# Ten expert slots instead of nine, other split products, early semaphore raises and an early ScalarE table

## The chip, the core and the metric

The kernel runs on one core of a Trainium2 chip. Its engines are TensorE (PE, matrix products; PEld are its weight loads), VectorE (DVE), ScalarE (ACT), GpSimd (POOL) and SyncE (SP, which here issues the DMAs). The metric is the device time of one execution in microseconds. The kernel before took 2484.46 us, the median of three runs (2478.58, 2484.46 and 2484.59); the execution that was profiled took 2483.02 us, of which 2481.2 us lie between its first and its last instruction.

## The reference

Two models run one after the other on 256 tokens of 1024 channels, in float32. The first has a mixer, an attention over 256 memory rows, and a layer of 32 experts; the second has four layers, each an attention of one of three kinds and a gated feed-forward.

```python
def moe_ffn(h, w_router, b_router, w_gate_up, b_gate_up, w_down, b_down):   # first model, last part
    logits = (hf @ w_router).astype(jnp.float32) + b_router.astype(jnp.float32)
    top_v, top_i = lax.top_k(logits, TOP_K)          # 4 of 32 experts for each token
    top_w = jax.nn.softmax(top_v, axis=-1)
...
        gu = xb @ w_gate_up[e] + b_gate_up[e]        # 1024 -> 2048
        gate = jnp.minimum(gu[:, :D_EXPERT], SWIGLU_LIMIT)
        up = jnp.clip(gu[:, D_EXPERT:], -SWIGLU_LIMIT, SWIGLU_LIMIT)
        glu = gate * jax.nn.sigmoid(SWIGLU_ALPHA * gate)
        return ((up + 1.0) * glu) @ w_down[e] + b_down[e]   # 1024 -> 1024

def swiglu(h, w_gu, w_out):                          # second model, in each of four layers
    gu = h @ w_gu                                    # 1024 -> 2 * 2816
    return (jax.nn.silu(gu[..., :FFN_DIM]) * gu[..., FFN_DIM:]) @ w_out
```

## The kernel before

Each engine has a program of its own, written out stage by stage (`stage(pe=..., act=..., dve=..., sp=...)`); semaphores order the engines among each other. A tensor of activations lies as 128 partitions x 8 blocks of 256 tokens.

**Weights outside the experts** come in units of 1 MB (28 in `pre` for the first model, the rest in `post` for the second) into a ring of four places. ScalarE rounds a unit to float32r (`w_hi`), VectorE takes the rest (`w_lo`), and PE makes three products of 128x128 weights and 128x256 activations for each block: high x high, low x high, high x low. At the program's beginning `first_act` (L2264) waits for the parameters and three constants; ScalarE's first work is the rounding of the first activations (L511), in front of which its table is loaded, then the first half unit (L2395).

**The experts** are 32 items or a few more (one for each expert, and one for each 64 tokens over the first 64), here 32. An item has six units of 2 MB: four of gate and up columns (`wgu`), two of down rows (`wdn`). `slots` (L2754) are nine places of 16 KB per partition in memory that earlier and later stages use for other things; unit n goes to place n mod 9. SP loads the first nine ahead, each as soon as its place is free (`moe_sp`, L2796), and every further one when PE has raised `moe_used` for the unit nine before it. The items 1 to 18 stand in a loop of six rounds of three items (`TRIPLES`), three items being two turns of the nine places; from item 19 (`TAIL`) on a loop over single items uses six places that stay the same. The work tiles of an item (`xg`, `sel`, `hid`, `ys`, `g_s` and others) lie in the columns 16 to 31 of `big`, in units of 256 columns (`area`). Because the tail's places count on from another value than the loop's, `moe_dve` (L3107) raises 14 semaphores by a constant first (L3108 to L3117), after the router's logits and before the choice of the four experts.

**The feed-forward** of a layer of the second model has 22 units of gate and up (`next_unit`, L2084; q counts them) and 11 of down rows. Of a unit h = 0 is the gate, h = 1 the up part, k the 8 blocks. `CUTS` (L2082) names products (q, h, k) whose first matmul is written as two of 128 columns instead of one of 256. Units q = 0 to 3 and the last two are written out; q = 4 to 19 are a loop of four pairs that runs twice.

Of the kernel before, what the change touches and what calls it, by code (L numbers as in the profile page):

```python
# [10 lines left out]
ACT = mybir.ActivationFunctionType  # L11
# [3 lines left out]
S = 256  # L15
P = 128
KB = D // P
NT = S // P
# [5 lines left out]
CAP = 64  # L24
# [6 lines left out]
SR = 2  # L31
UW = 2048
UNITS = 6
MSLOTS = 9
TRIPLES = 6
MASKED = -1e30


# [113 lines left out]
def program(nc, x, mem, consts, dft, params, pre, post, router, bgu, bdown, wgu, wdn, out):  # L152
    ctx = ExitStack()
    with ctx:
# [14 lines left out]
        spare = sb("spare", [P, 2 * UW])  # L169
# [25 lines left out]
        root = sb("root", [P, S])  # L195
        rstd = sb("rstd", [P, S])
        eps1 = sb("eps1", [P, 1])
# [28 lines left out]
        def area(at, n):  # L226
            return big[:, at * 256:(at + n) * 256]
# [5 lines left out]
        s_eps = sem("eps_set")  # L233
# [3 lines left out]
        moe_in = [sem(f"moe_in{i}") for i in range(MSLOTS)]  # L237
        moe_used = sem("moe_unit_used")
# [17 lines left out]
        s_sc, s_max, s_exp, s_prob, s_tr, s_pt, s_pv, s_o = (sem("att_" + n) for n in ("scores", "max", "exp", "prob", "turned", "probt", "pv", "out"))  # L256
# [166 lines left out]
        class Link:  # L423

            n = 0
# [203 lines left out]
        flat = prob[:, :, :].rearrange("p a n -> p (a n)")  # L629
# [102 lines left out]
        att_count = dict(sc=0, mx=0, exp=0, prob=0, tr=0, pt=0, pv=0, o=0)  # L732
# [1296 lines left out]
        def ffn_stage(l, hand, gain, eps):  # L2029
# [49 lines left out]

                return (t0 + 1 + h) % 2  # L2080

            CUTS = ((1, 1, KB // 2), (3, 0, 1)) if l == 1 else ((1, 1, 1),)  # L2082

            def next_unit(pe, u, q, i):  # L2084

# [172 lines left out]
        def first_dve(dve):  # L2258
            dve.memset(eps1[:, :], EPS1).then_inc(s_eps, 1)
            dve.memset(eps2[:, :], EPS2).then_inc(s_eps, 1)  # L2260
            dve.memset(eps12[:, :], EPS1 * EPS2).then_inc(s_eps, 1)
            dve.wait_ge(s_par, 16)

        def first_act(act):  # L2264
            act.wait_ge(s_par, 16)
            act.wait_ge(s_eps, 3)
        stage(act=first_act, dve=first_dve)


# [265 lines left out]
        ox_hi, ox_lo = rounded("x_out", 40, 56, False)  # L2535
        s_xqs, s_xor = sem("cross_q_scale"), sem("cross_out_rounded")

        def cross_stage(hand):


# [3 lines left out]
            b0 = dict(att_count)  # L2544
            for key in att_count:
                att_count[key] += HEADS
            scale = 256 ** -0.5
            q_scale, q_neg = sa[:, 48:50], sa[:, 50:52]
            MAX, NEG, SUM, INV = range(4)
# [168 lines left out]

        hm = area(64, 8).rearrange("p (k n) -> p k n", n=S)
        h2 = area(48, 8).rearrange("p (t n) -> p t n", t=NT)  # L2720
        gu_s = [area(16 + b, 1) for b in range(2)]
        hid = area(18, 2).rearrange("p (k n) -> p k n", n=CAP)
        xg = area(20, 2).rearrange("p (k n) -> p k n", n=CAP)
        ys = area(22, 2)
        selt = area(24, 1)
        rows_s = area(57, 2)
        sel = area(25, 1)[:, 0:NT * CAP].rearrange("p (t n) -> p t n", t=NT)
        selw = area(26, 1).rearrange("p (t n) -> p t n", t=NT)
        g_s, u_s, sg, gs = (area(27 + k, 1).rearrange("p (b n) -> p b n", b=2) for k in range(4))
        gt = area(31, 1)  # L2730
        POS, GATE = 32 * 256, 33 * 256
        pos_l, gate_l = (big[:, at:at + 256].rearrange("p (t l n) -> p t l n", t=NT, l=LEVELS) for at in (POS, GATE))
        own_bias = big[:, 34 * 256:34 * 256 + 2 * KB]
# [16 lines left out]
        ring01, ring23 = (ring[:, r:r + 2, :].rearrange("p r n -> p (r n)") for r in (0, 2))  # L2750
        at_whi, at_wlo, at_ht = (nc.alloc_sbuf_tensor_at(f"moe_w{k}", [P, 2 * UW], F32, offset=at)[:, :] for k, at in enumerate((w_hi_at, w_lo_at, ht_at)))
        at_hid = nc.alloc_sbuf_tensor_at("moe_w3", [P, 2 * UW], F32, offset=hid_at - UNIT)[:, :]
        at_hm = nc.alloc_sbuf_tensor_at("moe_w4", [P, 2 * UW], F32, offset=big_at + 64 * 1024)[:, :]
        slots = [area(0, 16), at_hid, spare[:, :], ring01, ring23, at_whi, at_wlo, at_ht, at_hm]  # L2754
        GU_SLOTS = 4

        s_bgu, s_rtr, s_bdn = (sem("moe_" + n + "_loaded") for n in ("gate_bias", "router", "down_bias"))
# [9 lines left out]
        PER = UNITS  # L2767


        TAIL = 3 * TRIPLES + 1  # L2770

        def place(i, l):

            return (PER * i + l) % MSLOTS

        AHEAD = {place(TAIL, l): 16 * (TAIL - (PER * TAIL + l) // MSLOTS) for l in range(PER)}

        def in_triple(t, j, l):

            n = PER * j + l  # L2780
            return t * (3 * PER // MSLOTS * 16) + (16 * (n // MSLOTS + 1) + AHEAD.get(n % MSLOTS, 0))

        def in_tail(i, l):

# [4 lines left out]
        def load_unit(sp, e, l, at):  # L2789
            src = wgu[e, l] if l < GU_SLOTS else wdn[e, l - GU_SLOTS]  # L2790
            sp.dma_start(slots[at], src.rearrange("a p n -> (a p) n")).then_inc(moe_in[at], 16)

        def load(sp, n):
            load_unit(sp, slice(n // PER, n // PER + 1), n % PER, n % MSLOTS)

        def moe_sp(sp):  # L2796
            for n in (2, 1):
                load(sp, n)
            sp.wait_ge(pre_done, N_PRE - 4)
            sp.dma_start(bgu_s, bgu).then_inc(s_bgu, 16)  # L2800
            sp.dma_start(rtr_s[:, :], router).then_inc(s_rtr, 16)
            for n in (0, 7):
                load(sp, n)
            sp.wait_ge(pre_lo, 2 * (N_PRE - 2))
            load(sp, 3)
            sp.wait_ge(pre_lo, 2 * N_PRE)
            load(sp, 4)
            sp.wait_ge(pre_done, N_PRE)
            load(sp, 5)
            load(sp, 6)  # L2810
            sp.wait_ge(s_lg, 1)
            load(sp, 8)
            sp.dma_start(bdn_s[:, :], bdown).then_inc(s_bdn, 16)
            for n in range(MSLOTS, 2 * PER):
                sp.wait_ge(moe_used, PER + n - MSLOTS + 1)
                load(sp, n)
            with sp.Fori(0, TRIPLES) as t:
                for j in range(3):
                    for l in range(PER):
                        n = PER * (2 + j) + l  # L2820
                        sp.wait_ge(moe_used, t * (3 * PER) + (PER + n - MSLOTS + 1))
                        load_unit(sp, bass.ds(t * 3 + (2 + j), 1), l, n % MSLOTS)
# [79 lines left out]
        def moe_pe(pe):  # L2902
# [140 lines left out]
            with pe.Fori(0, TRIPLES) as t:  # L3043
                for j in range(1, 4):
                    item(t * 3 + j, lambda l, j=j: (place(j, l), in_triple(t, j, l)))
# [59 lines left out]
            item(end, last=True)  # L3105

        def moe_dve(dve):  # L3107
            dve.sem_inc(moe_used, PER)  # L3108
            for at in AHEAD:
                dve.sem_inc(moe_in[at], AHEAD[at])  # L3110
            dve.sem_inc(m_gue, 2)
            dve.sem_inc(m_u, 2)
            dve.sem_inc(m_th, 2)
            dve.sem_inc(m_gs, 2)
            dve.sem_inc(m_ys, 1)
            dve.sem_inc(m_add, 4)
            dve.sem_inc(m_scat, 4)  # L3117
            for t_ in range(NT):
                ins = dve.max(top8[:, t_, :], logit[:, t_, :])
            link(ins, dve)  # L3120
# [354 lines left out]
```

## Time and profile before

| what | value |
|---|---|
| median of three runs | 2484.46 us |
| profiled execution, whole | 2483.02 us |
| its span (first to last instruction) | 2481.2 us |
| PE busy (matmuls) | 2425.2 us, 98% |
| PE weight loads | 1978.1 us, 80% |
| DVE busy | 1434.4 us, 58% |
| ACT busy | 1048.1 us, 42% |
| DMA moved | 676.19 MB, mean 273 GB/s |

The kernel's stages follow each other in time: the first model up to the experts, the 32 items of the experts (line L3084, which each item runs once, starts first at 231.1 us and last at 1107.3 us), and the second model's four layers. A busy share over the whole span therefore says little; what bounds a stage is read from a window of that stage. Matmuls are pipelined, so that PE's busy time is not time at its peak: two stretches that are both 100% busy can differ in how far apart the products start.

### The profile page before, as it was taken

How to read it: one execution, taken by the hardware profiler on the slowest of the kernel's cores; microseconds unless marked ns; L12 is line 12 of the kernel's file. 1: busy time of each engine (PE TensorE's matmuls, PEld its weight loads, DVE VectorE, ACT ScalarE, POOL GpSimd, SP SyncE). 2: the span in 40 equal slices, each digit the busy share in tenths (PEclk: the TensorE clock that was granted, in tenths of full speed). 3: DMA queues.
4: the chain of work that ended last, by engine and by line, in shares of the span. 5: the costliest groups of instructions: out<-in, count | busy, mean ns of one | idle time of the engine just before them, and what ended most of it. 6: DMA issues, size and time to landing. Idle time of an engine off the chain costs nothing.

```text
span 2481.2 us, 49721 instructions
## 1 busy us (share of the span) xinstructions
PE 2425.2 (98%) x19512; PEld 1978.1 (80%) x19512; DVE 1434.4 (58%) x2911; ACT 1048.1 (42%) x1850; POOL 0.2 (0%) x4
## 2 busy tenths in 40 slices
PE   8999999999999999999999999999999999999998
PEld 7997555555555555558999988999999999999998
DVE  6763333333332323328876687667777676688766
ACT  5452222222222222216754466445454554467544
POOL 0000000000000000000000000000000000000000
PEclk9999999999999999999999999999999999999999
DMA  7476999999999999996355542555655355544553
GB/s 277 157 283 279 428 431 431 431 431 431 432 432 431 431 431 432 431 431 250 132 196 193 187 156 88 187 187 187 218 183 170 130 199 197 190 165 162 203 188 102
DMA packets 71332, 676.19 MB, mean 273 GB/s; under 512 B 8480, under 2 KB 8736, under 8 KB 15648
## 3 DMA queue, kind: packets, MB, share of 16 engines
q1 hardware_dynamic: 71200, 674.33, 69.7%
q8 instruction: 96, 1.57, 0.2%
q14 instruction: 36, 0.29, 0.0%
HBM read 662.76 MB, written 1.05 MB: 268 GB/s over the span
## 4 chain that ended last, share of the span: by engine, by line
PE 79%; DMA 14%; ACT 3%; DVE 3%; issue 1%; SPq 0%; DVEq 0%; ACTq 0%
DMA moe_w<-wdn 12%; PE bank L2968 11%; PE bank_pair L2986 7%; PE bank_pair L323 7%; PE bank_pair L324 7%; PE bank_pair L325 7%; PE bank_pair L2104 6%; PE bank_pair L2105 6%; PE bank_pair L2106 6%; PE bank L323 4%; PE bank L325 4%; PE bank L324 4%; PE bank L2951 1%; PE bank_pair L2975 1%; DMA ring<-post 1%
## 5 line engine op out<-in xcount | busy, mean ns | idle before, releaser
L288 ACT ACTIVATE w_hi<-ring 128x1024 fp32r<-128x1024 f32 (+1 forms) x486 | 496.1, 1051 | 442.3 <-PE bank_pair L2106 204.6
L295 DVE TENSOR_TENSOR w_lo<-ring,w_hi 128x1024 fp32r<-128x1024 f32 (+1 forms) x488 | 581.8, 1217 | 159.2 <-ACT w_hi L288 158.7
L2104 PE MATMUL bank_pair<-ht,w_hi 128*128 128x256 f32 x1349 | 373.9, 278 | 0.2 <-DVE big L2179 0.2
L2105 PE MATMUL bank_pair<-ht,w_lo 128*128 128x256 f32 x1344 | 372.8, 277 | 0.0
L2106 PE MATMUL bank_pair<-ht,w_hi 128*128 128x256 f32 x1344 | 372.5, 277 | 0.0
L2968 PE MATMUL bank<-moe_w,big 128*64 128x256 f32 x2432 | 274.7, 381 | 0.0
L3183 DVE TENSOR_SCALAR big<-bank_pair,big 128x64 f32<-128x64 f32 x256 | 60.9, 280 | 339.0 <-PE bank_pair L2975 339.0
L2106 PEld LDWEIGHTS bank_pair<-ht,w_hi 128*128 128x128 f32 x1344 | 253.6, 189 | 0.0
L2104 PEld LDWEIGHTS bank_pair<-ht,w_hi 128*128 128x128 f32 x1349 | 253.0, 188 | 0.8 <-issue 0.3
L2105 PEld LDWEIGHTS bank_pair<-ht,w_lo 128*128 128x128 f32 x1344 | 252.3, 188 | 0.1
L2968 PEld LDWEIGHTS bank<-moe_w,big 128*64 128x64 f32 x2432 | 170.1, 137 | 92.2 <-issue 7.3
L3065 ACT ACTIVATE big<-bank 128x256 f32<-128x256 f32 x128 | 49.0, 383 | 409.1 <-PE bank L2968 409.1
L323 PE MATMUL bank_pair<-ht,w_hi 128*128 128x256 f32 x773 | 219.0, 284 | 0.6 <-DVE w_lo L295 0.3
L324 PE MATMUL bank_pair<-ht,w_hi 128*128 128x256 f32 x768 | 213.8, 278 | 0.0
L325 PE MATMUL bank_pair<-ht,w_lo 128*128 128x256 f32 x768 | 213.6, 278 | 0.0
L325 PE MATMUL bank<-hid_hi,w_lo 128*128 128x256 f32 x704 | 195.2, 277 | 0.0
L323 PE MATMUL bank<-hid_hi,w_hi 128*128 128x256 f32 x704 | 195.2, 277 | 0.0
L324 PE MATMUL bank<-hid_lo,w_hi 128*128 128x256 f32 x704 | 195.2, 277 | 0.0
L3215 DVE TENSOR_TENSOR xt<-xt,bank 128x512 f32<-128x512 f32 x66 | 42.4, 684 | 229.7 <-PE bank L3034 229.7
L2986 PE MATMUL bank_pair<-moe_w,big 128*64 128x512 f32 x608 | 143.7, 600 | 10.7 <-DMA moe_w<-wdn 10.7
L323 PEld LDWEIGHTS bank_pair<-ht,w_hi 128*128 128x128 f32 x773 | 145.4, 189 | 5.0 <-issue 3.0
L324 PEld LDWEIGHTS bank_pair<-ht,w_hi 128*128 128x128 f32 x768 | 144.4, 188 | 0.8 <-issue 0.7
(429 smaller groups left out, 4620.9 us busy)
## 6 DMA issues: line engine op xcount, KB each, us to landing
ring<-post SPq DMA_DIRECT2D x213, 1024.0 KB, 4.8
moe_w<-wgu SPq DMA_DIRECT2D x76, 2048.0 KB, 24.3
moe_w<-wdn SPq DMA_DIRECT2D x38, 2048.0 KB, 24.6
big<-wgu SPq DMA_DIRECT2D x26, 2048.0 KB, 25.2
ring<-wgu SPq DMA_DIRECT2D x19, 2048.0 KB, 21.1
spare<-wdn SPq DMA_DIRECT2D x19, 2048.0 KB, 24.4
ring<-pre SPq DMA_DIRECT2D x27, 1024.0 KB, 4.8
spare<-wgu SPq DMA_DIRECT2D x7, 2048.0 KB, 22.3
```

The source lines that it names most:

```text
L288: act.activation(w_hi[:, u % SR, cs], ring[:, u % R, cs], ACT.Copy).then_inc(ph.hi, 1)
L295: dve.tensor_tensor(w_lo[:, u % SR, cs], ring[:, u % R, cs], f32(w_hi[:, u % SR, cs]), ALU.subtract).then_inc(ph.lo, 1)
L323: pe.matmul(out[:, cs], wh, xh[:, cs], start=start and k == k0, stop=False, **kw)
L324: pe.matmul(out, wh, xl, start=False, stop=False, **kw)
L325: mm = pe.matmul(out, wl, xh, start=False, stop=stop and k == k1 - 1, **kw)
L2104: pe.matmul(o[:, c0:c1], wh[:, k, cs], ht[:, k, c0:c1], start=(k == 0), stop=False, skip_group_check=True)
L2105: pe.matmul(o, wl[:, k, cs], ht[:, k, :], start=False, stop=False, skip_group_check=True)
L2106: mm = pe.matmul(o, wh[:, k, cs], hl[:, k, :], start=False, stop=(k == KB - 1), skip_group_check=True)
L2968: mm = pe.matmul(bank[2 + f % 2][CAP * half:CAP * half + CAP, 0:S], xg[:, k, :], w[:, k, half, :], start=(k == 0), stop=(k == KB - 1))
L2986: mm = pe.matmul(bank[7][CAP * half:CAP * half + CAP, :], hid[:, 2 * m + k2, :], w[:, 2 * (m % 2) + k2, half, :], start=(m == 0 and k2 == ...
L3065: act.activation(gu_s[f % 2], bank[2 + f % 2][:, 0:S], ACT.Copy).then_inc(m_gue, 1)
L3183: ins = dve.tensor_scalar(g_s[:, f % 2, c_ * CAP:(c_ + 1) * CAP], bank[4 + f % 2][:, c_ * P:c_ * P + CAP], own_bias[:, 2 * f + c_:2 * f + ...
```

## The change

It has five parts: a tenth place for expert units in the columns 16 to 31 of `big`, with an early load for it, and the work tiles moved out of there; a loop of five rounds of five items instead of six of three (five items are three turns of ten places), so that the tail begins at item 26; the raises of semaphores moved to the program's beginning; a small activation in front of ScalarE's first waits; and other places for the products written as two.

```diff
-MSLOTS = 9
-TRIPLES = 6
+MSLOTS = 10
+ROUND = 5
+ROUNDS = 5
...
-            CUTS = ((1, 1, KB // 2), (3, 0, 1)) if l == 1 else ((1, 1, 1),)
+            CUTS = ((3, 0, 1), (3, 0, 3), (4, 0, 2)) if l == 1 else ((1, 1, 1), (2, 0, 2))
...
             dve.memset(eps12[:, :], EPS1 * EPS2).then_inc(s_eps, 1)
+            dve.sem_inc(moe_used, PER)
+            for at in AHEAD:
+                dve.sem_inc(moe_in[at], AHEAD[at])
+            dve.sem_inc(m_gue, 2)
...
+            dve.sem_inc(m_scat, 4)
             dve.wait_ge(s_par, 16)
 
         def first_act(act):
+            act.wait_ge(s_eps, 3)
+            act.activation(small[:, 62:63], eps1[:, 0:1], ACT.Copy)
             act.wait_ge(s_par, 16)
-            act.wait_ge(s_eps, 3)
...
-        gu_s = [area(16 + b, 1) for b in range(2)]
-        hid = area(18, 2).rearrange("p (k n) -> p k n", n=CAP)
-        xg = area(20, 2).rearrange("p (k n) -> p k n", n=CAP)
+        gu_s = [area(42 + b, 1) for b in range(2)]
+        hid = area(59, 2).rearrange("p (k n) -> p k n", n=CAP)
+        xg = area(44, 2).rearrange("p (k n) -> p k n", n=CAP)
...
-        slots = [area(0, 16), at_hid, spare[:, :], ring01, ring23, at_whi, at_wlo, at_ht, at_hm]
+        slots = [area(0, 16), at_hid, spare[:, :], ring01, ring23, at_whi, at_wlo, at_ht, at_hm, area(16, 16)]
...
-        TAIL = 3 * TRIPLES + 1
+        TAIL = ROUND * ROUNDS + 1
...
             load(sp, 4)
+            sp.wait_ge(s_pv, cross_heads[0])
+            load(sp, 9)
             sp.wait_ge(pre_done, N_PRE)
...
-            with sp.Fori(0, TRIPLES) as t:
-                for j in range(3):
+            with sp.Fori(0, ROUNDS) as t:
+                for j in range(ROUND):
...
         def moe_dve(dve):
-            dve.sem_inc(moe_used, PER)
-            for at in AHEAD:
-                dve.sem_inc(moe_in[at], AHEAD[at])
-            dve.sem_inc(m_gue, 2)
...
-            dve.sem_inc(m_scat, 4)
```

`cross_heads[0]` is the count that `s_pv` has when PE has multiplied the last head of the attention over the memory rows by its values, which lie in the columns that the tenth place takes.

ScalarE at the program's beginning, before (ht is the rounded activation, w_hi the rounded weights):

```order
L3362 UNCONDITIONAL_BRANCH [waits barrier_Pool_Activation_PE_DVE_SP_release]
L511 ACT_TABLE_LOAD [waits x_loaded,eps_set]
L511 ACTIVATE ht<-xt,par 128x256 [waits par_loaded]
...
L2395 ACTIVATE w_hi<-ring 128x1024 [waits first_half_unit_loaded]
L511 ACTIVATE ht<-xt,par 128x256 [waits x_rest_loaded]
```

The same place of the changed kernel:

```order
L3369 UNCONDITIONAL_BRANCH [waits barrier_Pool_Activation_PE_DVE_SP_release]
L2277 ACT_TABLE_LOAD
L2277 ACTIVATE small<-eps 128x1 [waits eps_set]
L512 ACTIVATE ht<-xt,par 128x256 [waits x_loaded,par_loaded]
...
L2407 ACTIVATE w_hi<-ring 128x1024 [waits first_half_unit_loaded]
L512 ACTIVATE ht<-xt,par 128x256 [waits x_rest_loaded]
```

The table's load stood behind the wait for the activations and now stands ahead of it, behind no wait at all.

SP's loads of the first expert units, before (ring holds the places 3 and 4, big and moe_w others; att_pv counts the heads' products with the values):

```order
L2791 DMA ring<-wgu 128x4096 [waits pre_unit_split]
L2791 DMA ring<-wdn 128x4096 [waits pre_unit_split]
L2791 DMA moe_w_58<-wdn 128x4096 [waits pre_unit_done]
L2791 DMA moe_w_59<-wgu 128x4096
L2791 DMA moe_w_62<-wgu 128x4096 [waits entry_logits]
L2813 DMA big<-bdown 128x256
L2791 DMA big<-wgu 128x4096 [waits moe_unit_used]
```

And of the changed kernel:

```order
L2806 DMA ring<-wgu 128x4096 [waits pre_unit_split]
L2806 DMA ring<-wdn 128x4096 [waits pre_unit_split]
L2806 DMA big<-wgu 128x4096 [waits att_pv]
L2806 DMA moe_w_58<-wdn 128x4096 [waits pre_unit_done]
L2806 DMA moe_w_59<-wgu 128x4096
L2806 DMA moe_w_62<-wgu 128x4096 [waits entry_logits]
L2830 DMA big<-bdown 128x256
L2806 DMA big<-wdn 128x4096 [waits moe_unit_used]
```

One load that needs no used unit is new, third in this piece; behind it nothing has changed its place.

PE in the feed-forward of layer l = 1, around the split product (3, 0, 1), before:

```order
L2106 MATMUL bank_pair<-ht,w_hi 128x256
L2104 MATMUL bank_pair<-ht,w_hi 128x128 x2
L2105 MATMUL bank_pair<-ht,w_lo 128x256
L2106 MATMUL bank_pair<-ht,w_hi 128x256
L2104 MATMUL bank_pair<-ht,w_hi 128x256
```

And in the changed kernel:

```order
L2107 MATMUL bank_pair<-ht,w_hi 128x256
L2105 MATMUL bank_pair<-ht,w_hi 128x128 x2
L2106 MATMUL bank_pair<-ht,w_lo 128x256
L2107 MATMUL bank_pair<-ht,w_hi 128x256
L2105 MATMUL bank_pair<-ht,w_hi 128x256
L2106 MATMUL bank_pair<-ht,w_lo 128x256
L2107 MATMUL bank_pair<-ht,w_hi 128x256
L2105 MATMUL bank_pair<-ht,w_hi 128x128 x2
```

The same split stays, and a second one follows it two blocks later.

## Rows read from the trace of the kernel before

**Rows 1.** The page's DMA issues: tiles, count, KB each, us to landing.
```profile
moe_w<-wgu SPq DMA_DIRECT2D x76, 2048.0 KB, 24.3
```

**Rows 2.** Windows of the expert stage: length, busy time of PE, PEld, DVE, ACT, POOL, PEclk, DMA share, GB/s.
```profile
255.00:745.00 490.00, 486.35 (x3512) 259.93 (x3510) 163.81 (x589) 112.34 (x248) 0.00 (x0) 1.00 1.01 431
755.00:1100.00 345.00, 325.73 (x2332) 179.18 (x2330) 109.50 (x393) 74.87 (x166) 0.00 (x0) 1.00 1.01 431
```

**Rows 3.** Line L3084, once in each item: duration in ns, first and last start.
```profile
L3084 ACT ACTIVATE big<-bank x19: 383/383/383, 231.1 to 729.2; 128x256 f32<-128x256 f32 x19
L3084 ACT ACTIVATE big<-bank x14: 383/383/383, 729.2 to 1107.3; 128x256 f32<-128x256 f32 x14
```

**Rows 4.** PE's waits from 755 to 1100 us: total, times, longest.
```profile
PE bank_pair L2986 <- DMA moe_w<-wdn: 9.9, 12, 0.9
PE bank L2968 <- DMA big<-wgu: 7.0, 12, 0.6
```

**Rows 5.** Windows in front of the expert stream, columns as in rows 2.
```profile
187.00:199.00 12.00, 10.87 (x93) 10.47 (x92) 7.34 (x10) 5.24 (x7) 0.00 (x0) 1.00 0.04 16
...
206.00:209.00 3.00, 3.00 (x30) 3.00 (x28) 0.69 (x2) 0.01 (x1) 0.00 (x0) 1.00 0.01 5
...
225.00:228.00 3.00, 3.00 (x30) 2.01 (x28) 0.17 (x1) 1.17 (x3) 0.00 (x0) 1.00 0.12 43
```

**Rows 6.** SP's timeline, issues of expert units: start, us, instruction.
```profile
198.28 0.33 SPq L2791 DMA_DIRECT2D ring<-wdn  x1
208.26 0.33 SPq L2791 DMA_DIRECT2D moe_w<-wdn  x1
...
227.18 0.33 SPq L2791 DMA_DIRECT2D big<-wgu  x1
```

**Rows 7.** Line L2583, the heads' products with the values: first and last start.
```profile
L2583 PE MATMUL bank<-big x32: 377/379/483, 164.3 to 186.6; 128*128 128x256 f32 x32
```

**Rows 8.** Timelines of ACT, DVE and PE at the program's beginning.
```profile
5.42 1.28 ACT L511 ACT_TABLE_LOAD   x1 [5.42 <-DMA xt<-xin]
6.72 1.71 ACT L511 ACTIVATE ht<-xt,par 128x256 fp32r<-128x256 f32 x4
8.33 1.04 ACT L2395 ACTIVATE w_hi<-ring 128x1024 fp32r<-128x1024 f32 x1
...
7.37 1.67 DVE L527 SCALAR_TENSOR_TENSOR ht<-xt,par,ht 128x256 fp32r<-128x256 f32 x4 [6.46 <-ACT ht L511]
...
10.68 0.58 PE L469 MATMUL bank_pair<-w_hi,ht 128*128 128x256 f32 x1 [10.68 <-DVE w_lo L295]
```

**Rows 9.** Timelines of DVE and PE between the logits and the experts' places.
```profile
213.08 0.41 DVE L2896 SCALAR_TENSOR_TENSOR big<-bank_pair,diff_small,par 128x32 f32<-128x32 f32 x2
214.85 0.29 DVE L3119 MAX8 big<-big 128x8 f32<-128x32 f32 x2 [1.36 <-issue]
...
216.92 0.41 PE L2911 MATMUL bank_pair<-big,con 128*128 128x32 f32 x2 [0.83 <-DVE big L3130]
```

**Rows 10.** Windows of the four feed-forwards (layers 1, 0, 2, 3), PE alone: length, busy, count.
```profile
1551.60:1719.80 168.20, 168.20 (x1431) 1.00 0.55 186
1255.60:1425.00 169.40, 169.40 (x1497) 1.00 0.56 193
2003.00:2172.90 169.90, 169.90 (x1502) 1.00 0.57 192
2298.90:2468.80 169.90, 169.90 (x1501) 1.00 0.49 168
```

**Rows 11.** PE's timeline at a split product of layer 0 and of layer 1.
```profile
1254.40 0.33 PE L2104 MATMUL bank_pair<-ht,w_hi 128*128 128x128 f32 x2
...
1254.86 0.28 PE L2104 MATMUL bank_pair<-ht,w_hi 128*128 128x256 f32 x1
...
1550.65 0.34 PE L2104 MATMUL bank_pair<-ht,w_hi 128*128 128x128 f32 x2
...
1551.11 0.28 PE L2104 MATMUL bank_pair<-ht,w_hi 128*128 128x256 f32 x1
```

More of the change, by code:

```diff
@@ L2261, in first_dve @@
             dve.memset(eps12[:, :], EPS1 * EPS2).then_inc(s_eps, 1)
+            dve.sem_inc(moe_used, PER)
+            for at in AHEAD:
+                dve.sem_inc(moe_in[at], AHEAD[at])
+            dve.sem_inc(m_gue, 2)
+            dve.sem_inc(m_u, 2)
+            dve.sem_inc(m_th, 2)
+            dve.sem_inc(m_gs, 2)
+            dve.sem_inc(m_ys, 1)
+            dve.sem_inc(m_add, 4)
+            dve.sem_inc(m_scat, 4)
             dve.wait_ge(s_par, 16)
         def first_act(act):
+            act.wait_ge(s_eps, 3)
+            act.activation(small[:, 62:63], eps1[:, 0:1], ACT.Copy)
             act.wait_ge(s_par, 16)
-            act.wait_ge(s_eps, 3)
         stage(act=first_act, dve=first_dve)
@@ L2536, in program @@
         s_xqs, s_xor = sem("cross_q_scale"), sem("cross_out_rounded")
+        cross_heads = []
         def cross_stage(hand):
@@ L2546, in cross_stage @@
                 att_count[key] += HEADS
+            cross_heads.append(att_count["pv"])
             scale = 256 ** -0.5
@@ L2720, in program @@
         h2 = area(48, 8).rearrange("p (t n) -> p t n", t=NT)
-        gu_s = [area(16 + b, 1) for b in range(2)]
-        hid = area(18, 2).rearrange("p (k n) -> p k n", n=CAP)
-        xg = area(20, 2).rearrange("p (k n) -> p k n", n=CAP)
-        ys = area(22, 2)
-        selt = area(24, 1)
+        gu_s = [area(42 + b, 1) for b in range(2)]
+        hid = area(59, 2).rearrange("p (k n) -> p k n", n=CAP)
+        xg = area(44, 2).rearrange("p (k n) -> p k n", n=CAP)
+        ys = area(61, 2)
+        selt = area(63, 1)
         rows_s = area(57, 2)
[L2727 to L2730, printed above, removed]
+        sel = area(46, 1)[:, 0:NT * CAP].rearrange("p (t n) -> p t n", t=NT)
+        selw = ssq[:, :].rearrange("p (t n) -> p t n", t=NT)
+        g_s, u_s, sg, gs = (a.rearrange("p (b n) -> p b n", b=2) for a in (flat[:, 2048:2048 + S], flat[:, 2048 + S:2048 + 2 * S], root[:, :], rstd[:, :]))
+        gt = area(36, 1)
         POS, GATE = 32 * 256, 33 * 256
@@ L2776, in program, with in_round @@
         AHEAD = {place(TAIL, l): 16 * (TAIL - (PER * TAIL + l) // MSLOTS) for l in range(PER)}
-        def in_triple(t, j, l):
+        def in_round(t, j, l):
             n = PER * j + l
-            return t * (3 * PER // MSLOTS * 16) + (16 * (n // MSLOTS + 1) + AHEAD.get(n % MSLOTS, 0))
+            return t * (ROUND * PER // MSLOTS * 16) + (16 * (n // MSLOTS + 1) + AHEAD.get(n % MSLOTS, 0))
         def in_tail(i, l):
@@ L2816, in moe_sp @@
                 load(sp, n)
-            with sp.Fori(0, TRIPLES) as t:
-                for j in range(3):
+            with sp.Fori(0, ROUNDS) as t:
+                for j in range(ROUND):
                     for l in range(PER):
                         n = PER * (2 + j) + l
-                        sp.wait_ge(moe_used, t * (3 * PER) + (PER + n - MSLOTS + 1))
-                        load_unit(sp, bass.ds(t * 3 + (2 + j), 1), l, n % MSLOTS)
+                        sp.wait_ge(moe_used, t * (ROUND * PER) + (PER + n - MSLOTS + 1))
+                        load_unit(sp, bass.ds(t * ROUND + (2 + j), 1), l, n % MSLOTS)
             sp.wait_ge(s_il, 3)
@@ L3042, in moe_pe @@
             item(0, lambda l: (place(0, l), 16 + AHEAD.get(place(0, l), 0)), first=True)
-            with pe.Fori(0, TRIPLES) as t:
-                for j in range(1, 4):
-                    item(t * 3 + j, lambda l, j=j: (place(j, l), in_triple(t, j, l)))
+            with pe.Fori(0, ROUNDS) as t:
+                for j in range(1, ROUND + 1):
+                    item(t * ROUND + j, lambda l, j=j: (place(j, l), in_round(t, j, l)))
             pe.wait_ge(s_il, 3)
@@ L3107, in moe_dve @@
         def moe_dve(dve):
-            dve.sem_inc(moe_used, PER)
-            for at in AHEAD:
-                dve.sem_inc(moe_in[at], AHEAD[at])
-            dve.sem_inc(m_gue, 2)
[L3112 to L3116, printed above, removed]
-            dve.sem_inc(m_scat, 4)
             for t_ in range(NT):
```

## The prediction

> **What bounds the kernel now.** I read the windows first, since the shares over the whole span mix stages, then in each stage what the waiting engine waits for.
>
> In the expert stage two windows differ [rows 2]. Up to 745 us PE is busy 486.35 of 490 us, afterwards 325.73 of 345; the DMA moves 431 GB/s in both, a share of 1.01, so it has nothing left. The items show the same [rows 3]: the first 18 distances are (729.2 - 231.1) / 18 = 27.67 us, the next 13 are (1107.3 - 729.2) / 13 = 29.08. A unit is 2048 KB [rows 1], 2.097 MB, at 431 GB/s 4.87 us, and six of them 29.2 us. So PE could do an item in 27.7 us, lives on the nine units loaded ahead until these are used up at about 730 us, and is then paced by the DMA; what it waits for there are landings of expert units [rows 4]. The stage ends when the last unit has landed: start of the uninterrupted stream (227.18 us, the first load that needs a used unit [rows 6]) plus the units not yet loaded. PE's reserve is 31 x 27.67 = 858 against 876 us from the first item to the last, 18 us.
>
> In front of that stream the DMA is nearly idle: a share of 0.04, 0.01 and 0.12 in three windows [rows 5].
>
> In the feed-forwards PE never pauses, yet its products don't start equally far apart [rows 10]: 169.40 / 1497 = 113.2 ns in layer 0, 113.1 and 113.2 in layers 2 and 3, but 168.20 / 1431 = 117.5 in layer 1. The granted clock is 1.00 in all four, the full one of 2.4 GHz, and the products are the same; the stretch keeps its distance from beginning to end. I take it as two rhythms of weight load and matmul, of which a stretch keeps the one that it fell into after its last disturbance.
>
> The rest are short chains: at the beginning PE waits for VectorE, and through it for ScalarE, until 10.68 us [rows 8]; between router and experts PE waits for the choice of experts [rows 9].
>
> **The change part by part.**
>
> *Tenth place.* The new load waits for the last product with the values, done at 186.6 us [rows 7], but stands behind the load issued at 198.28, so it goes out at about 198.7. One unit behind the other takes 2 x 4.87 us, until some 209 with the start of the first; the next loads go out at 208.26 [rows 6], behind an idle stretch that this fills [rows 5]. The three units of this group and the small bias are then done no later than before, by about 225, and the first load for a used unit at 227.18 finds a free queue. Behind the new wait stand only these loads, which wait for a later event anyway. So one unit less is left for the stream: -4.87 us. Bounds: 0, if the early load delays something, to -4.87. The 18 us reserve isn't used up.
>
> *Rounds of five and the tail.* The same items and units. From item 26 instead of 19 on, six places serve. The window of 755 to 1100 us lies in the old tail and moves its 431 GB/s with six. 0.
>
> *Work tiles elsewhere.* Same shapes and counts, other addresses. The trace doesn't show what an address costs. An item on PE may grow by 29.08 - 27.67 = 1.4 us before it beats the DMA; up to that it is hidden: 0, bounded by losing what the tenth place gives.
>
> *Semaphore raises.* 14 of them stand in the 1.36 us that VectorE spends in front of MAX8 [rows 9], about 0.09 us each. At the beginning they take the same 1.3 us after 0.9 us, where VectorE stands idle until 7.37 us [rows 8]: 0 there. At the router VectorE's chain comes 1.3 us earlier; PE waited 0.83 us between its filler products and L2911, and a weight load and start overlap with these, so it gains between 0.83 and 1.3: -1.0.
>
> *ScalarE's table.* The load of 1.28 us begins when the activations land, at 5.42 us [rows 8]. Without it rounding starts at 5.4 and ends at about 7.1; then ScalarE needs the first half unit. That landed before 8.33, at which ScalarE took it without a pause; being issued right behind the first activations, 512 KB each, it should land 1.2 to 1.9 us after them (at 431 or 277 GB/s), at 6.6 to 7.3. So -1.28 to -1.0, and PE's start moves from 10.68 to about 9.5: -1.2. I find no wait of PE for weights between 14 and 100 us, so this stays; through the router it moves the start of the stream as well.
>
> The Trainium skill says (ScalarE: Activation LUTs, What ACT_TABLE_LOAD costs) that a switch costs about 1.28 us of load and about 1.38 of drain, 2.66 in all. By it the sum would be 1.4 us lower. The trace doesn't agree: the next ACTIVATE starts at 6.72, 0.02 us after the load's end [rows 8].
>
> It also says (DMA: Bandwidth & Descriptors, Where 436 GB/s comes from) that reads from HBM are held to about 358 GB/s for a core. By it a unit, and the tenth place, would be worth 5.9 us, an estimate from that page. The trace has 431 [rows 2].
>
> *Split products.* A split costs PE one more start: from the split's start to that of the product three later it takes 1254.86 - 1254.40 = 0.46 us [rows 11] where three distances of 113 ns make 0.34, so 0.12 us. Executed are 5 now and 10 afterwards (two in each of three layers; in layer 1 two, and one in the loop that runs twice): +0.6 us. The effect is on the rhythm. Of the last splits of the four layers three were followed by the short one and one, at 1550.65, by the long one [rows 10, 11]. In layer 1 it will be followed by a second after two blocks, a third in the next pair and once more in the loop; each is a new chance, and I expect the short rhythm. It saves 1431 x (117.54 - 113.16) ns = 6.3 us; bounds 0 and -6.3. In the other layers the new split falls into a stretch that has the short rhythm already; the trace has no split in such a stretch. Bounds 0, and a fall into the long one: some 1500 products x 4.38 ns = 6.6 us a layer. I take 0, nearest to three of four.
>
> **Sum**, against the profiled execution's 2483.02 us (span 2481.2): -4.9 - 1.0 - 1.2 - 6.3 + 0.6 = -12.8, which gives 2470.2. The median of the runs lies 1.4 us above that execution. Half of it added: 2471 us.
>
> **Rivals.**
>
> *The long rhythm stays in layer 1* (or comes in one other layer): one term of 6.3 is gone, 2477 us. For it: the split at (3, 0, 1), which stays, is the one that was followed by the long rhythm. Against: three further splits. One of the three runs of before is 6 us shorter than the others, as this term would be; so one execution may not be like another.
>
> *The new split breaks the short rhythm in layers 0, 2 and 3.* The three stretches ahead of it are equal, so one outcome would hold in all: 3 x 6.6 = 19.8 us, 2491 us, slower than before. It decides at the second or third product behind (2, 0, 2): distances that stay at 118 ns. For it: one in four [rows 10]. Against: three in four. With the long rhythm in layer 1 too it would be 2497.
>
> *The tenth place brings nothing*, because its load pushes the units behind it past the point where they are needed, or because PE's item reaches 29.1 us at the new addresses: 2476 us. Against: the idle stretches [rows 5] and 1.4 us of slack an item.
>
> *The early pieces are swallowed*: a late half unit takes the 1.2 us, another wait the 1.0: 2473 us.
>
> **How the numbers follow.** The forecast with the swallowed pieces (2467 to 2474) gets 0.53, the long rhythm once 0.17, no gain from the tenth place 0.10, the broken rhythm 0.12, two of these at once (about 2482) 0.05, less than 2467 0.03. A measurement of this kernel can tell about 0.3%, 7.5 us: faster means under 2477.0, slower over 2491.9. Faster: 0.53, 0.03, 0.06 of the 0.10 (2476 lies close to the bound) and 0.06 of the 0.17, in all 0.68. Slower: half of the broken rhythm, 0.06. The same: 0.26. The range 2465 to 2482 leaves out the broken rhythm and the low end, some 0.15; the likeliest case's own range is 2467 to 2474.
>
> **What would show it.** Right: ScalarE's table load before 3 us and PE's first product at about 9.5; MAX8 directly behind the logits; ten loads ahead of the first used unit, and that at about 225 us; the items at 27.7 us for three or four longer than before, and the last at about 1100; four feed-forwards at 113 ns. Wrong: a distance of 117.5 ns in any of them, a DMA share under 1 between 250 and 1090 us, items over 28 us in the first half, or a first wait of PE for a landing earlier than at 730 us.

## The result and the profile after

The changed kernel took 2482.96 us (median of 19 runs, 2480.09 to 2486.41), the kernel before beside it 2478.81 us (19 runs, 2476.01 to 2484.89): a ratio of 1.0014, 95% interval 1.0007 to 1.002. The forecast was 2471 us, faster. The profiled execution of the changed kernel took 2483.70 us (span 2481.8), 0.7 more than that of before; the two are unlike in where they spend it.

Line L3101 is L3084 of before [rows 3]; the items of the experts in the changed kernel (duration in ns, first and last start):

```profile
L3101 ACT ACTIVATE big<-bank x32: 384/384/384, 229.5 to 1113.8; 128x256 f32<-128x256 f32 x32
...
L3101 ACT ACTIVATE big<-bank x2: 384/384/384, 368.4 to 403.4; 128x256 f32<-128x256 f32 x2
...
L3101 ACT ACTIVATE big<-bank x2: 384/384/384, 403.4 to 431.0; 128x256 f32<-128x256 f32 x2
```

From the first item to the last it takes 884.3 us instead of 876.2. Most distances are 27.6 us, as in the first part of before; but four, behind the items 5, 10, 15 and 20 (the first item is item 0), are 35.0, 33.7, 35.1 and 33.8 us. They are the places where PE's loop of five items jumps back to its beginning. PE's waits from 225 to 1120 us show the same from PE's side: none for a landing any more [rows 4], instead four that the profile puts down to "issue", a wait for nothing that it knows:

```profile
PE bank L2985 <- issue: 18.2, 4, 4.8
PE bank L3051 <- ACT big L3114: 6.0, 30, 0.2
```

The first of them in PE's timeline (start, us, instruction), and the windows around it (length, busy time of PE, PEld, DVE, ACT, POOL, PEclk, DMA share, GB/s):

```profile
386.49 1.13 PE L3051 MATMUL bank<-big 64*128 64x256 f32 x8 [0.20 <-ACT big L3114]
387.43 1.06 PE L3051 MATMUL bank_pair<-big 64*128 64x256 f32 x8
393.25 3.26 PE L2985 MATMUL bank<-moe_w,big 128*64 128x256 f32 x14 [4.76 <-issue]
```

```profile
384.00:388.60 4.60, 4.29 (x28) 2.33 (x24) 0.97 (x2) 2.66 (x4) 0.00 (x0) 1.00 1.01 435
388.60:393.20 4.60, 0.00 (x0) 0.00 (x0) 1.59 (x4) 0.00 (x0) 0.00 (x0) 0.82 1.00 424
393.20:399.00 5.80, 5.75 (x30) 3.41 (x32) 0.00 (x0) 0.00 (x0) 0.00 (x0) 0.56 1.01 427
399.00:405.00 6.00, 6.00 (x56) 3.83 (x54) 1.42 (x6) 1.43 (x4) 0.00 (x0) 1.00 1.01 434
```

PE stands for 4.76 us, and when it starts again its granted clock is 0.56 on average over 5.8 us, mostly the lower level of 1.2 GHz: 30 products there, 56 in the next 6.0. The branch at the loop's end (L3060) lasts 6203, 5714, 6099 and 5899 ns; the five branches of before that jump back (L3043) last 208 to 228. The four long distances hold 137.6 - 4 x 27.63 = 27.1 us more, of which 18.2 are the stall and the rest the lower clock. And 31 x 27.63 + 0.8 + 27.1 = 884.4: PE alone now sets the stage, where the DMA did.

The page's DMA queues show what comes along with it. q8 fetches the engines' programs, in pages of 16 KB (before: 96 packets, 1.57 MB):

```profile
q8 instruction: 139, 2.28, 0.3%
```

These are 43 pages more, and the window 255 to 1100 us holds them all: 49 there, 6 before. From one jump to the next (532.1 to 676.3 us) q8 moves ten:

```profile
q8 instruction: 10, 0.16, 0.4%
```

One of them falls into each of the four jumps. In the kernel before, the turn of three items from 333 to 416 us moves none.

The rest went as told or nearly so. ScalarE's table now loads at 0.72 us, and its rounding starts at 5.10, but the first half unit is there only at 7.85 (L2407; ACT and PE, start and us), so PE's first product comes 0.46 us earlier [rows 8], not 1.2:

```profile
0.72 1.28 ACT L2277 ACT_TABLE_LOAD   x1 [0.72 <-PEq L3472]
...
5.10 1.71 ACT L512 ACTIVATE ht<-xt,par 128x256 fp32r<-128x256 f32 x4 [2.89 <-DMA xt<-xin]
...
7.85 1.06 ACT L2407 ACTIVATE w_hi<-ring 128x1024 fp32r<-128x1024 f32 x1 [1.04 <-DMA ring<-pre]
...
10.22 0.58 PE L470 MATMUL bank_pair<-w_hi,ht 128*128 128x256 f32 x1 [10.22 <-DVE w_lo L296]
```

At the router MAX8 follows the logits at once, and PE's fillers run on into L2928 without a wait [rows 9]:

```profile
212.57 0.41 DVE L2913 SCALAR_TENSOR_TENSOR big<-bank_pair,diff_small,par 128x32 f32<-128x32 f32 x2
213.01 0.29 DVE L3126 MAX8 big<-big 128x8 f32<-128x32 f32 x2
```

```profile
212.83 2.75 PE L2924 MATMUL bank_pair<-con 128*128 128x256 f32 x12
215.42 0.30 PE L2928 MATMUL bank_pair<-big,con 128*128 128x32 f32 x2
```

The tenth load goes out at 198.15 us, fills the gap at 206 to 209, and the first load of a used unit, at 225.56 instead of 227.18 [rows 6], finds a queue that is just running empty (the unit ahead of it lands at 226.82) [rows 5]:

```profile
206.00:209.00 3.00, 3.00 (x30) 3.00 (x28) 1.20 (x3) 0.51 (x1) 0.00 (x0) 1.00 1.02 431
225.00:228.00 3.00, 3.00 (x32) 1.99 (x30) 0.00 (x0) 0.38 (x1) 0.00 (x0) 1.00 0.71 162
...
965.00:975.00 10.00, 9.80 (x86) 6.55 (x84) 2.56 (x5) 3.05 (x5) 0.00 (x0) 1.00 0.73 300
```

The last of these rows is new: where the tail over six places begins, the DMA loses some 3 us, 10 x (431 - 300) / 431. And all four feed-forwards (same windows as [rows 10], PE, PEclk, DMA) now run at 113 ns:

```profile
1551.60:1719.80 168.20, 167.27 (x1473) 1.00 0.54 192
1255.60:1425.00 169.40, 169.40 (x1495) 1.00 0.54 192
2003.00:2172.90 169.90, 169.90 (x1501) 1.00 0.54 192
2298.90:2468.80 169.90, 169.90 (x1501) 1.00 0.48 168
```

From the last item's L3101 to the end it takes 1368.0 us, in the profiled execution of before 1373.9.

### The profile page after: what moved, and what is told of

It reads as the page before. It is cut to its first block, busy times and chain, and to the rows that moved or that the text cites. A ratio compares the mean times of both kernels' runs of the same rounds, so it can differ in the third digit from the quotient of the medians.

```text
span 2481.8 us, 49674 instructions
## 1 busy us (share of the span) xinstructions
PE 2428.5 (98%) x19517; PEld 1972.0 (79%) x19517; DVE 1434.0 (58%) x2911; ACT 1049.0 (42%) x1851; POOL 0.2 (0%) x4
## 3 DMA queue, kind: packets, MB, share of 16 engines
q8 instruction: 139, 2.28, 0.3%
## 4 chain that ended last, share of the span: by engine, by line
PE 93%; ACT 3%; DVE 2%; issue 2%; DMA 0%; SPq 0%; DVEq 0%; ACTq 0%
PE bank L2985 19%; PE bank_pair L3003 9%; PE bank_pair L324 7%; PE bank_pair L325 7%; PE bank_pair L326 7%; PE bank_pair L2105 6%; PE bank_pair L2106 6%; PE bank_pair L2107 6%; PE bank L324 4%; PE bank L326 4%; PE bank L325 4%; PE bank L2968 2%; PE bank_pair L2992 2%; PE bank L3051 1%; PE bank_pair L3051 1%
## 5 line engine op out<-in xcount | busy, mean ns | idle before, releaser
L2105 PE MATMUL bank_pair<-ht,w_hi 128*128 128x256 f32 (+1 forms) x1354 | 372.8, 277 | 0.1
L2107 PE MATMUL bank_pair<-ht,w_hi 128*128 128x256 f32 x1344 | 371.2, 276 | 0.0
L2985 PE MATMUL bank<-moe_w,big 128*64 128x256 f32 x2208 | 259.2, 391 | 18.2 <-issue 18.2
L3190 DVE TENSOR_SCALAR prob<-bank_pair,big 128x64 f32<-128x64 f32 x256 | 60.9, 279 | 345.1 <-PE bank_pair L2992 345.1
L2106 PEld LDWEIGHTS bank_pair<-ht,w_lo 128*128 128x128 f32 x1344 | 252.4, 188 | 0.1
L2985 PEld LDWEIGHTS bank<-moe_w,big 128*64 128x64 f32 x2208 | 158.5, 140 | 106.4 <-issue 34.2
L324 PE MATMUL bank_pair<-ht,w_hi 128*128 128x256 f32 x773 | 219.5, 285 | 0.4 <-DVE w_lo L296 0.3
L325 PE MATMUL bank_pair<-ht,w_hi 128*128 128x256 f32 x768 | 214.3, 279 | 0.0
L326 PEld LDWEIGHTS bank_pair<-ht,w_lo 128*128 128x128 f32 x768 | 144.8, 189 | 0.0
```

The source lines that it names most:

```text
L324: pe.matmul(out[:, cs], wh, xh[:, cs], start=start and k == k0, stop=False, **kw)
L325: pe.matmul(out, wh, xl, start=False, stop=False, **kw)
L326: mm = pe.matmul(out, wl, xh, start=False, stop=stop and k == k1 - 1, **kw)
L2105: pe.matmul(o[:, c0:c1], wh[:, k, cs], ht[:, k, c0:c1], start=(k == 0), stop=False, skip_group_check=True)
L2106: pe.matmul(o, wl[:, k, cs], ht[:, k, :], start=False, stop=False, skip_group_check=True)
L2107: mm = pe.matmul(o, wh[:, k, cs], hl[:, k, :], start=False, stop=(k == KB - 1), skip_group_check=True)
```

## The experiments

My theory: PE holds a limited stretch of its program. Built, an item is 416 PE instructions; the loop's body was 1248 with three items and is now 2080 with five (the traces count 1251 and 2085 executed in a turn). Too long to be held whole, it is fetched anew at each jump back. The Trainium skill (Runtime: NRT & Kernel Launch, Instruction fetch mechanics) says that PE holds 128 KiB, 2048 instructions, filled in blocks of 16 KiB, and that a taken branch to code outside a window of two blocks has to wait for a block. The trace agrees in the size of the packets (2.28 MB in 139) and in the stall; it doesn't agree with a window of two blocks, 512 instructions, since the loop of 1248 jumps back in 0.2 us. The rivals: the ten places themselves, or the moved work tiles, make PE wait at each turn of the places.

**PE's rounds written out.**

```diff
-            with pe.Fori(0, ROUNDS) as t:
+            for t in range(ROUNDS):
```

> The changed kernel with PE's 25 items of the rounds written out one behind the other, no loop over rounds; SP's loop stays, the ten places stay. Theory (code): the loop body of five items is too long for what PE holds of its program, so each of the four jumps back waits for code, 4.55 us without a product and 6.1 to 7.5 us longer between two items with the lower granted clock behind it, 27.1 us in all, against a reserve of some 18. Then all distances of items are 27.63 until the reserve is used, the waits put down to issue (18.2) are gone, and the last item starts at 229.5 + 873 = about 1102 instead of 1113.8 (182 units of 4.87 us from 225.6 on, and 1.7 us for some 45 pages of code more): 2471 to 2472 us. Rival (places): the ten places or the moved tiles make PE wait at each third turn of the places; then the four distances of 34 to 35 us stay and the time is 2483.

2480.35 us, ratio 1.0004 (0.9994 to 1.0014). No branch among the 25 items, no wait put down to issue, distances of 27.6 until the reserve is used:

```profile
L3101 ACT ACTIVATE big<-bank x32: 383/383/383, 230.4 to 1108.8; 128x256 f32<-128x256 f32 x32
```

The jump is the cause of the stalls; ten places and moved tiles stay, and PE doesn't wait for them. But the last item starts at 1108.8, not at 1102: of the 11.8 us that were to come back from 1113.8, 5.0 did. The forecast of 2471 to 2472 missed by 8 us: something else takes what the tenth place gives.

**Nine places, the rest of the change kept.**

```diff
-MSLOTS = 10
-ROUND = 5
-ROUNDS = 5
+MSLOTS = 9
+ROUND = 3
+ROUNDS = 6
...
-            sp.wait_ge(s_pv, cross_heads[0])
-            load(sp, 9)
```

> The changed kernel with nine places and six rounds of three items as before, without the tenth place's load; moved work tiles, early raises, early table and the new splits stay. Theory (code): no stall, items of 27.63 us, then 29.2, last item at about 1107.3 - 1.6 = 1105.7; time 2478.8 - 1.6 = 2477, a little less where layer 1 had the long distance (2475 to 2477). Rival (moved tiles): work tiles at their new addresses hold PE up, and the time stays near 2483.

2478.19 us, ratio 0.9997 (0.9987 to 1.0007); items from 228.8 to 1105.9 with the old distances. So the moved tiles cost nothing in the experts' stage. The forecast of 2475 to 2477 missed by 1.2 us; behind the experts this trace takes 1371.2 us, the longest of all with 113 ns in layer 1, and why is open.

**The tenth place filled once.** Units 0 to 9 have a place each, every later unit n goes to (n - 1) mod 9; three written items, then rounds of three.

> The changed kernel with the tenth place filled once, with the tenth unit, and never again: all further units go round nine places, so that a round is three items again and PE's loop body is short. Items 1 to 3 are written out, the rounds hold the items 4 to 18. Theory (code): the gain of the tenth place shows in full, since the stream still has one unit less: no stall, last item at about 1105.7 - 4.9 = 1100.8, time 2477 - 4.9 = 2472. Rival (places): the tenth place pushes loads that are needed, or brings nothing; then 2477 and a last item at 1105.7.

2477.07 us, ratio 0.999 (0.9979 to 1.0001); no stall, but the last item at 1108.7, not 1100.8, and 5 us over the forecast. Two rows tell why (columns as above):

```profile
210.00:217.00 7.00, 7.00 (x26) 6.01 (x26) 2.43 (x13) 4.50 (x8) 0.00 (x0) 0.56 0.99 414
...
270.00:300.00 30.00, 29.80 (x212) 15.45 (x210) 10.76 (x40) 6.70 (x15) 0.00 (x0) 1.00 0.96 380
```

In this execution the granted clock fell at the router, to 0.56 over 7 us, and the first expert product came at 224.7 us instead of 221.2 with nine places. And from 270 to 300 us the DMA moves 380 instead of 431 GB/s, 3.5 us lost: the tenth unit's place isn't given back, so that soon after the start no place is free (this reason is argued from the code).

**A body of six items with nine places** (the kernel before with `TRIPLES = 8`, and PE's rounds of six items, four times).

> The kernel before, nine places, with PE's rounds of six items instead of three (four rounds; the items 1 to 24 stand in rounds instead of 1 to 18), nothing else. Theory (code): three jumps back of about 6 us each, distances of 34 to 35 us behind the items 6, 12 and 18, no other change of an item; 3 x 6.8 = 20.4 us against a reserve of 18.8, so nearly hidden: last item at 1107 to 1110, time 2479 to 2481, PE's waits for landings gone. Rival (places): with nine places and the old tiles there is nothing to wait for: jumps of 0.2 us, waits as before.

2485.43 us, a single run. Three branches of 5780, 6620 and 6003 ns, distances of 33.7, 35.5 and 33.7 us behind the items 6, 12 and 18:

```profile
PE bank L2968 <- issue: 14.1, 3, 5.2
```

So the stall needs neither the tenth place nor the moved tiles. The time I had missed by 4 us at least: I had counted the stalls alone. The items end DMA-bound, at 1114.1, and the trace has 44 pages in the window 255 to 1100 where before has 6. Pages were left as a possible cost of their own.

**Eight places for gate and up, two for down.** The places repeat after two items.

> The changed kernel with its ten places divided: eight for gate and up units, by odd and even item, two for down units. The places then repeat after two items, PE's loop holds two items instead of five, and code pages are fetched only at its beginning and end. Theory (code): no stall at a jump, no landing late by 1 us behind a page, and the tenth place gives its whole unit: landings 4.87 us apart, the last at 1120.2 - 4.9 = about 1115 (1120.2 with nine places and the early parts), last item at about 1101, time 2478.2 - 4.9 = 2473.3. Rival (a place brings nothing, since the stream starts later or the places are short): last landing 1120, time 2478.

2485.67 us, ratio 1.003 (1.0019 to 1.0041): slower, against my forecast. Up to unit 170 the stream is what I expected (that unit lands at 1013.4 us, 1019.5 before, 1016.5 with the early parts alone, whose stream began 1.6 us sooner than this one), so that the tenth place is worth 4.7 us there. Then the tail's six places begin, at item 30, and the DMA idles, 22 x (431 - 336) / 431 = 4.8 us:

```profile
1040.00:1062.00 22.00, 20.35 (x139) 10.21 (x136) 5.83 (x19) 4.78 (x10) 0.00 (x0) 1.00 0.87 336
```

The last unit lands at 1121.9. And since a down unit is loaded behind the gate units of the item after it, PE waits for down units alone, 28.8 us, and has more left to do when the last has landed: last item at 1117.5. The plan for the places failed, not the worth of one.

**The kernel before with PE's rounds written out** (`TRIPLES = 8`), to price the pages alone.

> The kernel before, nine places, with PE's rounds written out (24 items one behind the other), nothing else: no jump, no tenth place, but some 34 pages of code more during the stream. Theory (a page makes one DMA engine late, and a unit lands with its last engine): five to seven landings late by about 1 us, mean distance 4.905 instead of 4.87, last landing at 1122.0 + 5 = 1127, time 2478.6 + 5 = 2483.5. Rival (pages cost their bytes): 34 x 16 KB at 431 GB/s are 1.3 us, time 2480. Rival (pages cost nothing): 2478.6.

2483.76 us, ratio 1.0021 (1.0012 to 1.003), as the first theory said. The queues from 255 to 1100 us, this kernel and then the one before:

```profile
q1 hardware_dynamic: 24910, 362.80, 100.4%
q8 instruction: 39, 0.64, 0.3%
```

```profile
q1 hardware_dynamic: 24998, 364.15, 100.7%
q8 instruction: 6, 0.10, 0.0%
```

The pages bring 0.54 MB, but 1.35 MB of units are missing. Landings are 4.902 us apart instead of 4.870, and the last is at 1127.6 us instead of 1122.0. The tail begins at item 25 instead of 19, too, but no dip like that at 965 us shows. So 33 pages cost 5.6 us of a DMA-bound stream, 0.17 us each, where their bytes would be 0.04. That a page holds up one of the 16 DMA engines, and a unit lands with its last engine, fits this and was not measured by itself: of the forecast late landings of 1 us there was none here, but five of 0.6 to 0.7 us (in the run written out with ten places there were seven of about 1 us).

**The early parts alone** (raises and the table's activation).

> The kernel before with two parts of the change alone: the raises at the program's beginning and the small activation in front of ScalarE's first waits. By the prediction: PE's first product at 9.5 instead of 10.7, its first expert product 2.2 us earlier (221.3), time 2478.6 - 2.2 = 2476.4. By the traces of the changed kernel and of the first three runs, in which the first product came at 9.7 to 11.0: the table's part is lost to the landing of the first half unit, which scatters by more than it gives; 2477 to 2478.

2476.10 us against 2478.43, ratio 0.9992 (0.9983 to 1.0002): 2.3 us less, as the prediction had it, though the interval just includes no change. In its profiled execution the half unit came at 7.08 us, and PE started at 9.45:

```profile
7.08 1.06 ACT L2406 ACTIVATE w_hi<-ring 128x1024 fp32r<-128x1024 f32 x1 [0.26 <-DMA ring<-pre]
...
9.45 0.58 PE L469 MATMUL bank_pair<-w_hi,ht 128*128 128x256 f32 x1 [9.45 <-DVE w_lo L295]
```

**The new splits alone.**

> The kernel before with the new split products alone. By the prediction's mechanism: layer 1 at 113 ns in every run, so that the runs of before around 2484 (about one in three) have no counterpart, the others stay where they are; median 2478 to 2479, highest under 2483. Rival (the new split breaks the short rhythm in other layers, or other stretches change instead): a spread as before, median 2479 to 2482.

2479.28 us, ratio 1.0003 (0.9993 to 1.0012): no difference. But the kernel before has no run near 2484 here either; its 29 runs on the chip of this kernel and the three ahead of it end at 2480.87, where on the chip of the other experiments 8 of 25 and 6 of 23 lie over 2482. So this run can't tell what the new splits do. Layer 1 from 1555 to 1620 us (PE, PEclk, DMA) in the early parts alone, which have the old splits, and in the profiled execution of before:

```profile
1555.00:1620.00 65.00, 65.00 (x576) 1.00 0.57 195
```

```profile
1555.00:1620.00 65.00, 65.00 (x554) 1.00 0.57 192
```

The first has 113 ns with the old splits, and so have the four other profiled kernels with the old splits. The execution that I had predicted from is the only one of all fourteen with 117 ns in layer 1. That the other runs near 2484 have it too fits their times; none of them was profiled.

**Ten places for 30 units, then nine.** Three turns of ten places, then units go round nine; items 1 to 5 written out, four rounds of three items.

```diff
+            return n % MSLOTS if n < TEN else (n - TEN) % TURN
...
+            return n - MSLOTS if n < TEN + TURN else n - TURN
```

> The changed kernel with ten places for the first 30 units only (three turns) and nine from unit 30 on, so that rounds are three items again and PE's loop is short; items 1 to 5 are written out, the rounds hold the items 6 to 17. Differs from the run with the tenth place used once in that the tenth place goes out of use when several loads are already under way, so that the DMA isn't starved by it. Theory (a place is worth one unit where neither a stall, nor pages, nor a starved DMA takes it): no landing late by more than 1 us, last landing at 1120.1 (early parts) - 4.9 + 1 = 1116, last item at about 1100.5, time 2476.1 - 4.9 + 1 = 2472. Rival (the tenth place brings nothing): 2476 to 2478, last landing at 1120.

2474.36 us against 2478.13, ratio 0.9979 (0.997 to 0.9989): with the next run one of the two versions whose interval lies below 1. The forecast of 2472 missed by 2.4 us. Items from 232.2 to 1105.5; in this execution the clock fell at the router as it did with the place filled once:

```profile
210.00:217.00 7.00, 7.00 (x25) 5.97 (x25) 2.44 (x13) 4.50 (x8) 0.00 (x0) 0.55 1.00 414
```

**The same with the old splits.**

> The same with the split products of the kernel before. Theory: as the run beside it within 1 us (the splits alone measured 2479.3 against 2478.4, not told apart), 2471 to 2473, unless layer 1 falls into the long rhythm in some runs, which then stand 6 us higher. Rival (the new splits are worth something in each run): 2475 or more.

2475.72 us, ratio 0.9987 (0.9976 to 0.9998); the number is the rival's. Its clock stayed whole at the router, and the items run from 229.5 to 1103.6. Three of its 12 runs lie between 2479.3 and 2481.3, none of the twelve above does; that the splits decide this isn't shown.

How much of the gain is the tenth place's? The early parts alone had 0.9992. These two runs lie 1.3 and 0.5 thousandths below that, less than the intervals can tell apart. In their traces the stream, from the first load of a used unit to the last landing, takes 892 us, where nine places take 895 (the traces of before, of nine places, of the early parts and of the splits): 3 us of the unit's 4.87. The window 255 to 1100 us holds 14 pages instead of 6; at 0.17 us each that is 1.4 of the rest, an estimate.

**Eight places, a body of four items** (the kernel before; 24 units are three turns of eight).

> The kernel before with eight places instead of nine and PE's rounds of four items (24 units are three turns of eight); the place at the end of the activations is left out. Theory (code): a body of four items is 1664 instructions by the program's size (416 an item; five are 2080) and still fits, so jumps take 0.2 us and no page is fetched in the rounds; theory (a place is worth one unit): the stream has one unit more, last landing at 1122.0 + 4.9 = 1127, time about 2483.5. Rival (what fits is less than four items): jumps of 6 us and items of 34 us behind each fourth. Rival (a place is worth nothing): last landing at 1122, 2478.5.

2483.76 us, a single run. No wait put down to issue, 8 pages in the window: 1664 instructions still fit. The stream has one unit more; unit 170 lands at 1024.5 us instead of 1019.5, and the last item starts at 1112.3 instead of 1107.3:

```profile
L3083 ACT ACTIVATE big<-bank x32: 384/384/384, 230.5 to 1112.3; 128x256 f32<-128x256 f32 x32
```

From nine to eight, a place is worth its unit, 5 us.

**A quarter of each unit in the rounds.**

> The changed kernel in which SP's loads within its rounds (units of the items 2 to 26) move only the first 32 of 128 partitions of a unit, so that DMA has three quarters of its time free there; the products of these items are therefore not those of the reference. Theory (the code page of a jump waits behind unit loads in the DMA's queues): jumps take clearly less than 6 us, 2 to 3, and the distances there fall from 34 or 35 to about 31. Rival (fetching code takes its 6 us in any case): jumps of 5.7 to 6.2 us as in the changed kernel.

2479.89 us, a single run. The rival was nearer. With the DMA moving 116 GB/s between 540 and 640 us the branches still last 5313, 5324, 5239 and 5279 ns, not 2 to 3 us:

```profile
540.00:640.00 100.00, 99.40 (x728) 53.81 (x726) 33.70 (x125) 22.23 (x51) 0.00 (x0) 1.00 0.48 116
...
PE bank L2986 <- issue: 15.4, 4, 3.9
```

So some 5.3 us of the branch are there even without a full stream, the price of fetching the loop's beginning anew; the full stream adds 0.4 to 0.9.

## Why the prediction was wrong

**"Rounds of five and the tail ... 0" is the step that failed.** I counted the items' units and places, and not the code: PE's four jumps back cost 27.1 us, against a reserve that I had put at 18 and used only to say that nothing was near it. With items of 27.63 us it is 18.9, and the excess of 8.2 is the stage's 8.1 us from the first item to the last. The term measured +8.1 net of the tenth place, not 0, and took the tenth place's gain with it. The written-out rounds removed the stalls, and a body of six with nine places made three. The tail was not at 0 either: six places behind ten leave the DMA idle for some 3 us, which PE's delay hid here and which the run with eight and two showed.

**Tenth place, -4.87:** right as the worth of a place (5.0 us from nine to eight; 4.7 up to the tail with eight and two), wrong as a gain of this change. Where PE sets the end it brings nothing; and where code pages come along they cost as much: with the rounds written out the last unit landed at 1123.1 us, with nine places in rounds of three at 1120.2. Even ten places then nine don't show 4.87 us in the time of the kernel, over what the early parts give. That the load itself fits into the idle stretch was right.

**Work tiles, 0:** right; the items keep 27.63 us at the new addresses.

**Raises, -1.0:** right. From PE's product 200 to its product 1600 the traces without the raises take 179.6 us, those with them 178.5 to 178.7 (where the clock stayed whole), 1.1 less.

**Table, -1.2:** it did what it says, but the half unit's landing at 6.6 to 7.3 us, on which the term rests, did not always hold. In nine executions with the early table the first product came between 9.45 and 11.03 us, mean 9.9; in five without it between 10.41 and 10.88, mean 10.7. So 0.7, and in this execution 0.46. Both early parts together measure 2.3 us in the medians (2.2 was forecast), with an interval from 4.2 less to 0.5 more.

**Split products, -6.3 + 0.6:** in the profiled pair it came out as told: layer 1 went from 117.5 to 113 ns, no other feed-forward left it, and the rest of the kernel behind the experts is 5.9 us shorter. But that the new splits did this isn't shown, and for the pair it may be luck: all five other profiled kernels with the old splits have 113 ns in layer 1, too. In the median there was no 6.3 us to gain. The working set the sum against an execution at 2483.02 and moved the answer up by 0.7, where the median of more runs stood 4.2 lower; three runs, of which one was 6 us shorter, had said that much.

Together, against the median: early parts -2.3; stalls less the tenth place +8.1; behind the experts 1368.0, where the twelve other traces with 113 ns in layer 1 lie between 1367.0 and 1371.2, mean 1369.1, so some -1.1: +4.7, from single traces and medians. Measured were 4.15.

Of the rivals "the tenth place brings nothing" came nearest in kind, by another way than the two it named: PE's item didn't reach 29.1 us, four of the 31 took 34.4. Its time was 2476. That "two of these at once" stood at about 2482 is luck: none of its pairs is what happened. Of the four signs that I had named against me two were there (items over 28 us in the first half, a DMA share under 1 at 965 us); what I lacked was the question of how long a loop's body may be.

## What to carry to other kernels

Before a loop's body is made longer, count its instructions for that engine: here 1664 went through, and 2080 cost 6 to 7.5 us at each jump. A period in buffers need not be a period in code: ten places for some turns and nine afterwards kept the short body. And take the baseline from several runs: where runs cluster, see in which cluster the profiled execution lies.

## What the runs showed of the hardware

The branch of a jump back to code that has to be fetched lasts 5.2 to 5.3 us with the DMA at 116 GB/s and 5.7 to 6.6 in a full stream. PE stands for 3.8 to 5.2 us of it, and behind it needs 1.5 to 2.9 us more, with the granted clock at half at first: 5.5 to 7.9 us in all. Bodies of 1248 and 1664 instructions jump back in 0.21 to 0.23 us and fetch nothing; 2080 and 2496 do fetch. Where between 1664 and 2080 it begins no run shows.

Unrolling removes the jumps but not the pages: 33 of them took 5.6 us from a stream that fills the DMA. And the clock fell at the router in some executions (0.55 over 210 to 217 us, PE busy throughout) and not in others of nearly the same program: with ten places then nine the first expert product came 2.7 us later by it than in the run with the old splits. Why is open.
